# The gates' columns of the first projection computed inside the time mixing, three matmuls at a time

## The edit

- The first projection makes only the recurrence's columns. While it does, each of the first 11 tiles of x's high and low part is stored to DRAM (`x_parts`).
- The time mixing makes the gates' columns: 3 chunks of 512 columns x 11 tiles = 33 pieces, each of 8 turns of three matmuls. A step of the time mixing holds 16 turns, placed between its parts on TensorE; ScalarE loads x's parts and the weights, makes the weights' high part and copies a finished piece from PSUM; VectorE makes the weights' low part.
- To free one PSUM bank for the turns, u moves into the recurrence's banks, the products of group 1 into banks 1 and 4, the turned r into bank 1, and one mask of group 1 is made before the blocks of two instead of after them.

```diff
-CW_REC, CW_GATE, CW_ODD = REC_W // 8, GATE_W // 6, AW
+CW_REC, CW_GATE, CW_ODD = REC_W // 8, GATE_W // 3, AW
 # project_in, sync engine, for each tile n
+                if parts_out is not None and n < X_TILES:
+                    sp.wait_ge(s["x_split"], n + 1)
+                    for j, part in enumerate((x_high, x_low)):
+                        sp.dma_start(parts_out[n, :, j, :, 0:rows], part[:, :, lo:lo + rows].bitcast(FP32)).then_inc(s["parts_stored"], 16)
 # time_mix
-        PREP, S_BANK, U_BANK, R_BANK = 2, 3, 5, 6
+        PREP, S_BANK, G_BANK, R_BANK = 2, 3, 5, 6
+        U_AT = GW
+        turn_bank = {"b": PREP, "z": S_BANK, "k": S_BANK + 1, "r": 1}
+        a_bank = lambda g, h: 1 + 3 * h if g else 2 + h
+        PIECES = [(c, t) for c in range(GATE_W // CW_GATE) for t in range(X_TILES)]
+        TURNS = KD * len(PIECES)
+        A_STEP = KD * SLOTS
 # vector engine, before the steps and at a change of chunk
+            def low_gw(c, k):
+                i = KD * c + k
+                dve.wait_ge(s["gw_high"], i + 1)
+                v.tensor_tensor(gw_low[:, k, :], gw[:, i % GW_RING, :], gw_high[:, k, :].bitcast(FP32), ALU.subtract).then_inc(s["gw_low"], 1)
...
-                     (mask_zb, t + 1, 0), (blocks_of_two, t + 1, 0), (mask_zb, t + 1, 1), (blocks_of_two, t + 1, 1),
+                     (mask_zb, t + 1, 0), (blocks_of_two, t + 1, 0), (mask_zb, t + 1, 1), (masks, t + 1, 1, 0), (blocks_of_two, t + 1, 1),
 # scalar engine
+            def load_gx(n):
+                t, slot = PIECES[n][1], n % SLOTS
+                act.dma_start(gx[:, slot, :, :, 0:x_rows(t)].bitcast(FP32), x_parts[t][:, :, :, 0:x_rows(t)]).then_inc(s[f"gx{slot}"], 16)
+            def gate_turns(t, *slots):
+                for i in slots:
...
+                    n, k = divmod(turn, KD)
+                    if k == KD - 1:
+                        act.wait_ge(s["g_mm"], turn + 1)
+                        a.copy(gstage[0:rows, n % SLOTS, :], bank[G_BANK][0:rows, :]).then_inc(s["g_out"], 1)
+                        if n + SLOTS < len(PIECES):
+                            load_gx(n + SLOTS)
+                    if switch(turn):
+                        act.wait_ge(s["g_mm"], turn + 1)
+                        high_gw(*switch(turn))
+            for k in range(KD):
+                high_gw(0, k)
 # tensor engine
+            def gate_turns(t, *slots):
+                for i in slots:
...
+                    if k == 0:
+                        pe.wait_ge(s[f"gx{slot}"], 16 * (n // SLOTS + 1))
+                        if n:
+                            pe.wait_ge(s["g_out"], n)
+                    if tile == 0:
+                        pe.wait_ge(s["gw_low"], KD * c + k + 1)
+                    for j, (x, w) in enumerate(((0, gw_high), (0, gw_low), (1, gw_high))):
+                        m = mm(bank[G_BANK][0:rows, :], gx[:, slot, x, k, 0:rows], w[:, k, :],
+                               start=(k == 0 and j == 0), stop=(k == KD - 1 and j == 2))
+                    m.then_inc(s["g_mm"], 1)
...
+                run([(rec, t - 1, 0, "values"), (blocks_of_two, t, 0), (blocks_of_two, t, 1), (gate_turns, t, 0), (rec, t - 1, 0, 0), (gate_turns, t, 1),
+                     (level_y, t, 1), (gate_turns, t, 2), (level_tx, t, 1),
+                     (prep_cum, t + 1), (rec, t - 1, 0, 1), (gate_turns, t, 3), (level_y, t, 2), (prep_pend, t + 1), (gate_turns, t, 4), (level_tx, t, 2),
+                     (rec, t - 1, 0, 2), (gate_turns, t, 5), (prep_lora_T, t + 2), (gate_turns, t, 6, 7), (rec, t - 1, 0, 3), (level_y, t, 3), (prep_w, t + 2),
+                     (rec, t - 1, 1, "values"), (gate_turns, t, 8), (level_tx, t, 3),
+                     (rec, t - 1, 1, 0), (gate_turns, t, 9), (level_y, t, 4), (prep_a, t + 2), (rec, t - 1, 1, 1), (gate_turns, t, 10), (level_tx, t, 4),
+                     (rec, t - 1, 1, 2), (gate_turns, t, 11),
+                     (level_y, t, 5), (turn, t + 1, "b"), (rec, t - 1, 1, 3), (gate_turns, t, 12), (turn, t + 1, "z"), (level_tx, t, 5),
+                     (gate_turns, t, 13), (turn, t + 1, "k"), (gate_turns, t, 14), (turn, t + 1, "r"), (gate_turns, t, 15),
+                     (products, t + 1, 0), (products, t + 1, 1)])
 # decoder_step
-            project_in(nc, "ei", x_high, x_low, chunks(a["w_rec"], CW_REC, rec_tiles) + chunks(a["w_gate"], CW_GATE, gate_tiles), even_in,
-                       x_source=a["xT"], ident=ident, pad_rows=pad_rows)
+            project_in(nc, "ei", x_high, x_low, chunks(a["w_rec"], CW_REC, rec_tiles), even_in,
+                       x_source=a["xT"], ident=ident, pad_rows=pad_rows, parts_out=x_parts)
```

More of the change, by code:

```diff
@@ L94, in _, with project_in @@
                         sp.sem_clear(sem)
-def project_in(nc, ph, x_high, x_low, chunks, kept, x_source=None, ident=None, pad_rows=(), few=None):
+def project_in(nc, ph, x_high, x_low, chunks, kept, x_source=None, ident=None, pad_rows=(), few=None, parts_out=None):
     NB = 6
@@ L122, in project_in @@
         s = Sems(nc, ctx, ph, "one ident_zero ident w_high w0_high w0_low w_split tile_done even_out odd_out "
-                              "x_high x_split x_loaded0 x_loaded1 " + " ".join(f"stored{i}" for i in range(NB)), kept)
+                              "x_high x_split x_loaded0 x_loaded1 parts_stored " + " ".join(f"stored{i}" for i in range(NB)), kept)
         block = ctx.enter_context(nc.Block())
@@ L400, in time_mix @@
         rhs, U = sb("rhs", [P, GW]), sb("U", [P, GW])
+        part = lambda name, shape: ctx.enter_context(nc.sbuf_tensor(f"em_{name}", shape, FP32R))
+        gx = part("gx", [P, SLOTS, 2, KD, P])
+        gw_high, gw_low = part("gw_high", [P, KD, CW_GATE]), part("gw_low", [P, KD, CW_GATE])
+        gw = sb("gw", [P, GW_RING, CW_GATE])
+        gstage = sb("gstage", [P, SLOTS, CW_GATE])
         S = sb("S", [P, 4, GW])
@@ L444, in tx_count, with switch @@
             return 2 * (LEVELS * t + lv) + g + 1
-        turn_bank = {"b": PREP, "z": S_BANK, "k": S_BANK + 1, "r": U_BANK}
+        turn_bank = {"b": PREP, "z": S_BANK, "k": S_BANK + 1, "r": 1}
+        a_bank = lambda g, h: 1 + 3 * h if g else 2 + h
+        a_pair = lambda g: psum[:, 1:5:3, :] if g else psum[:, 2:4, :]
         STEPS = NT + 2
+        PIECES = [(c, t) for c in range(GATE_W // CW_GATE) for t in range(X_TILES)]
+        TURNS = KD * len(PIECES)
+        A_STEP = KD * SLOTS
+        def switch(turn):
+            n, k = divmod(turn, KD)
+            return (PIECES[n][0] + 1, k) if n + 1 < len(PIECES) and PIECES[n + 1][0] != PIECES[n][0] else None
         def run(parts):
@@ L490, in sides, with store_gates @@
                                dram[e_rows[e], :].rearrange("p (q h v) -> p q h v", q=2, h=2)[:, :, h, :])
+            def store_gates(n):
+                c, t = PIECES[n]
+                sp.wait_ge(s["g_out"], n + 1)
+                sp.dma_start(gates_out[t * P:t * P + x_rows(t), c * CW_GATE:(c + 1) * CW_GATE], gstage[0:x_rows(t), n % SLOTS, :])\
+                    .then_inc(s[f"g_stored{n % SLOTS}"], 16)
             load(0)
@@ L509, in _ @@
             for t in range(STEPS):
+                for n in range(SLOTS * t - SLOTS, SLOTS * t):
+                    if 0 <= n < len(PIECES):
+                        store_gates(n)
                 if t == 1:
@@ L521, in _ @@
                 sp.wait_ge(s[f"stored{b}"], 32 * len(range(b, NT, SLOTS)))
+                sp.wait_ge(s[f"g_stored{b}"], 16 * len(range(b, len(PIECES), SLOTS)))
             sp.wait_ge(s["state_out"], 16 * (2 + 2 * 4))
@@ L704, in mask_zb, with masks @@
                 dve.wait_ge(s["a_mm"], 2 * t + g + 1)
-                src = psum[:, 2 + 2 * g:4 + 2 * g, :].rearrange("p h (l k i) -> p l h k i", l=2, k=4)[:, :, :, ZB, :]
+                src = a_pair(g).rearrange("p h (l k i) -> p l h k i", l=2, k=4)[:, :, :, ZB, :]
                 v.tensor_tensor(AM[:, t % SLOTS, group[g], ZB, :].rearrange("p (l h) i -> p l h i", h=2), src,
                                 c_kinds[:, ZB].unsqueeze(1).unsqueeze(1).broadcast_to([P, 2, 2, CHUNK]), ALU.mult).then_inc(s["zb_in"], 1)
-            def masks(t, g):
-                for h in range(2):
-                    src = bank[2 + 2 * g + h].rearrange("p (l k i) -> p l k i", l=2, k=4)
+            def masks(t, g, *of):
+                for h in of:
+                    src = bank[a_bank(g, h)].rearrange("p (l k i) -> p l k i", l=2, k=4)
                     v.tensor_tensor(AM[:, t % SLOTS, HP * g + h:HP * g + HP:2, RB:, :], src[:, :, RB:, :],
@@ L730, in level, with turned_w @@
                                     each(c_off[lv - 1], HP), ALU.mult).then_inc(s["ym"], 1)
+            def low_gw(c, k):
+                i = KD * c + k
+                dve.wait_ge(s["gw_high"], i + 1)
+                v.tensor_tensor(gw_low[:, k, :], gw[:, i % GW_RING, :], gw_high[:, k, :].bitcast(FP32), ALU.subtract).then_inc(s["gw_low"], 1)
+            def turned_w(t, *slots):
+                for i in slots:
```

(87 more changed lines are left out.)

22 lines of the change are left out of this document (11 added, 11 removed).

## The computation

```python
def even_mix(x, shift_prev, s0, conv_prev, w_in, w_out, rw, conv_w):
    p = x @ w_in
    pA, zA, pB, zB = jnp.split(p, [...], axis=-1)
    yA, shift_new, s_new = rwkv7_mix(pA, shift_prev, s0, *rw)      # the time mixing
    yB, conv_new = short_conv_mix(pB, conv_prev, conv_w)           # b * conv(c * h)
    y = jnp.concatenate([yA * jax.nn.silu(zA), yB * jax.nn.silu(zB)], axis=-1) @ w_out
    return y, shift_new, s_new, conv_new
```

## Where the time went without the edit

| what | value |
|---|---|
| time, median of 3 runs | 2365.03 us (2364.68 to 2365.41) |
| span of the profiled execution, slowest core | 2371.5 us (cores: 2342.8 to 2371.5) |
| TensorE matmuls busy, share of the span | 1884.4 us, 79% |
| VectorE / ScalarE / GpSimd busy | 825.7 / 411.9 / 886.1 us |
| mean granted TensorE clock, die 0 / die 1 | 0.890 / 0.895 |
| first projection (ei) | from 0 to about 727 us |
| time mixing (em) | from about 740 to about 1480 us |

### Its profile

One profiled execution on the slowest core, in us unless ns is written; L12 is line 12 of the kernel. 1 busy time (PEld: TensorE's weight loads), 2 busy tenths in 40 slices (PEclk: granted clock), 3 DMA queues, 4 the chain that ended last, 5 costly groups with the idle time before them and its releaser, 6 DMA issues. The chain is left out here.

```text
span 2371.5 us, 49478 instructions; the slowest of 8 cores (2342.8 to 2371.5 us)
## 1 busy us (share of the span) xinstructions
PE 1884.4 (79%) x22061; PEld 1594.2 (67%) x22061; DVE 825.7 (35%) x1463; ACT 411.9 (17%) x873; POOL 886.1 (37%) x487
## 2 busy tenths in 40 slices
PE   4999999999993657878788888088968999963354
PEld 4999999999992546777777777034436777752221
DVE  3200000000001627878887876144441000041224
ACT  2100000000000212333333333011211000031210
POOL 3111111113314515656565653366632557400102
PEclk9999999999996768998989899598878999976777
DMA  7411122112214491121212110654513333248422
GB/s 195 131 65 51 66 68 68 64 63 82 81 44 105 104 162 40 41 65 41 65 40 65 40 41 12 179 189 151 158 30 123 112 111 108 76 121 178 148 87 73
DMA packets 112795, 215.98 MB, mean 91 GB/s; under 512 B 14508, under 2 KB 64356, under 8 KB 112408
## 3 DMA queue, kind: packets, MB, share of 16 engines
q1 hardware_dynamic: 102448, 171.26, 26.6%
q0 software_dynamic: 10112, 41.53, 5.3%
q10 hardware_dynamic: 24, 0.02, 0.0%
HBM read 161.94 MB, written 69.26 MB: 97 GB/s over the span
## 5 line engine op out<-in xcount | busy, mean ns | idle before, releaser
L196 PE MATMUL ei_ps<-ei_w_high,x_high 128*128 128x336 f32 (+4 forms) x1616 | 493.3, 305 | 30.0 <-DVEq L240 23.1
L196 PE MATMUL ei_ps<-ei_w_high,x_low 128*128 128x336 f32 (+4 forms) x1616 | 493.8, 306 | 0.0
L196 PE MATMUL ei_ps<-ei_w_low,x_high 128*128 128x336 f32 (+4 forms) x1616 | 493.4, 305 | 0.0
L196 PEld LDWEIGHTS ei_ps<-ei_w_high,x_high 128*128 128x128 f32 (+2 forms) x1616 | 296.4, 183 | 32.4 <-DVEq L240 23.1
L196 PEld LDWEIGHTS ei_ps<-ei_w_low,x_high 128*128 128x128 f32 (+2 forms) x1616 | 296.7, 184 | 1.8
L196 PEld LDWEIGHTS ei_ps<-ei_w_high,x_low 128*128 128x128 f32 (+2 forms) x1616 | 295.8, 183 | 1.8
L225 DVE COPY ei_stage<-ei_ps 128x336 f32<-128x336 f32 (+4 forms) x101 | 48.3, 479 | 587.3 <-PE ei_ps L196 587.3
L161 POOL TENSOR_TENSOR ei_w_high<-ei_w,ei_one 128x2688 fp32r<-128x2688 f32 (+1 forms) x13 | 54.2, 4166 | 505.9 <-PE ei_ps L196 497.4
L1164 PE MATMUL eo_b<-eo_w,eo_yT 128*128 128x512 f32 (+1 forms) x352 | 178.1, 671 | 8.7 <-ACT eo_yT L1279 8.7
L196 PE MATMUL oi_ps<-oi_w_high,x_high 128*128 128x512 f32 (+1 forms) x352 | 142.7, 405 | 6.1 <-POOL oi_w_low L164 6.1
L225 ACT COPY ei_stage<-ei_ps 128x336 f32<-128x336 f32 (+4 forms) x101 | 42.1, 416 | 599.3 <-PE ei_ps L196 599.3
(11 more groups left out here) (269 smaller groups left out, 3254.0 us busy)
## 6 DMA issues: line engine op xcount, KB each, us to landing
oi_w<-in_odd_w_in POOLq DMA_DIRECT2D x10, 2048.0 KB, 9.9
s_p<-ei_stage SPq DMA_DIRECT2D x120, 168.0 KB
eo_taps<-s_p SPq DMA_DIRECT2D x30, 512.0 KB, 8.9
em_cur<-s_p SPq DMA_DIRECT2D x32, 384.0 KB, 5.4
em_prv<-s_p SPq DMA_DIRECT2D x32, 384.0 KB, 7.2
ei_w<-in_w_rec POOLq DMA_DIRECT2D x8, 1344.0 KB, 8.5
s_p<-oi_stage SPq DMA_DIRECT2D x42, 256.0 KB, 2.0
out_kv_sample<-in_cache SPq DMA_DIRECT2D x1, 8160.0 KB
```

The lines of the kernel that those rows point to most:

```text
L196: mm = nc.tensor.matmul(ps[n % NB][0:rows, 0:cw], x[:, k, lo:lo + rows], y[:, b, k, 0:cw], start=(k == 0 and i == 0), stop=(k == KD - 1 an ...
```

## A guess before measuring

TensorE, never idle in the first projection, was taken as the bound, so only idle time filled by turns could gain: -186 + 123 + 12 + 8 + 28 = -15 us, and 5 us from the clock, giving 2345 us; range 2295 to 2392 us.

## Measured

Change in run time: +2.7%.

The changed kernel takes 2436.87 us (median of 4 runs, 2417.38 to 2487.28) against 2365.22 us of the kernel before on the same chip: a ratio of 1.0273, with a 95% interval of 1.0222 to 1.0324. It is slower. The profiled executions span 2371.5 us before and 2415.4 us after on their slowest cores; the mean over the eight cores goes from 2355.4 to 2402.8 us. The profiled run is the fastest of the changed kernel; the median of the three in the ratio is 2427.33 us, 62 us above the kernel before, so some 15 us of the difference are not in the ledgers.

The account below looks back on a forecast made before the run.

Parts of the forecast that it names:

- What leaves the first projection: 186 us, less 28 us for storing x's parts: First projection: 1584 gates' matmuls leave, saving 186 us; 11 MB of stores of x's parts add 28 us.
- A turn costs 0.71 us: Time-mixing steps: each of 264 turns of 512-column matmuls takes 0.71 us, 16 of them 11.3 us a step.
- 3.4 us of idle time in a step can be filled: Time-mixing step: of 6.7 us TensorE idle, about 3.4 us can be filled by turns.
- The clock gives back 5 us in all: Loose half of a step, granted clock 0.84 against 0.99: turns keep TensorE busier, 5 us regained in all.
- No turn stands in the wait for the blocks of two: Time-mixing step: about 3.2 us of idle is TensorE's wait for VectorE's blocks of two, where no turn is placed.
- The mask ahead of the blocks of two adds 0.5 us: Time-mixing step: one mask now put ahead of the blocks of two, about 0.5 us.
- 8 us ahead of the first step: Before the first time-mixing step: eight weight pieces loaded and split, 8 us.
- The steps held up by the copy of the attention caches hide most of their turns, 12 us for the two: Time-mixing steps starved by the copy of the caches: they hide most of their turns, adding 12 us.
- The sum: Whole kernel: -186 + 123 + 12 + 8 + 28 = -15 us, the 123 us for some 14.5 ordinary steps.
- The way to the other side that the forecast named: Time mixing: turns fill nothing, only push back waits on VectorE and ScalarE, 195 us, time 2410 us; slower had 0.33.

## Review

### Why the prediction was wrong

The forecast was 2345 us, faster than before; the kernel got slower by 2.7%. The main cause: 792 matmuls that took 186 us as a stream in the first projection cost more among the small matmuls of the time mixing than the idle time they fill. They stand there in turns of three, 16 turns a step. In an ordinary step the 16 turns cost 14.7 us, all else on TensorE gives back 4.5 us, and the tail grows by 2.4 us, that is the stretch from the products of the next tile to the end of its blocks of two, in which TensorE waits for VectorE. A step goes from 39.8 to 52.4 us, and all steps together grow by 195 us, while the first projection got only 164 us shorter. With 44 of the 48 matmuls of a step left out the step is 42.4 us.

- **What leaves the first projection: 186 us, less 28 us for storing x's parts.** Right. It ends 163.6 us earlier, so by difference the stores cost 22.8 us; no run left them out. The forecast read its 28 us from the slack in the DMA's share, and the changed kernel moves 269 to 286 GB/s between 60 and 80 us, with TensorE busy 57 and 73% of the time instead of 100%.
- **A turn costs 0.71 us.** This is the first term that was mis-sized. The duration came from a stream of equal matmuls. Alone between groups of 64x64 matmuls a turn takes 0.89 us, on the mean of all 16 a step 0.92 us, which is 3.4 us a step more. About 0.8 us of these 3.4 is the clock: the first two turns stand behind the long wait, at a granted clock of 0.50, and take 1.58 and 1.18 us; with that wait all but taken away by moving GpSimd's token shift the same 16 turns took 13.9 us. The rest is the price of standing alone. With eight turns in a row the same matmuls take 0.71 us each again. Which part of TensorE's work makes that price wasn't taken apart.
- **3.4 us of idle time in a step can be filled.** Nearly right: TensorE's idle time outside the tail fell from 3.0 to 0.1 us a step. The 4.5 us that came back hold 1.6 us more. They fit with the clock: TensorE's time at half clock outside the turns and the tail fell from 5.9 to 1.2 us a step.
- **The clock gives back 5 us in all.** Not seen. An ordinary step has 7.6 us at half clock before and 7.3 us after. The mean clock of the steps rises from 0.90 to 0.93 only because the same 7.3 us stand in a longer step, now in the tail and under the first two turns.
- **No turn stands in the wait for the blocks of two.** Right, and it was a dear choice. With five turns a step moved there the ratio to the kernel before is 1.0078, with eight 0.9964: the eight took 5.7 us, the stretch that holds them was no longer than without them, and the step fell from 52.4 to 47.4 us. The forecast saw the wait and priced it as 3.2 us that are not filled; it did not ask what the turns cost that stand elsewhere at a time when TensorE waits for nothing.
- **The mask ahead of the blocks of two adds 0.5 us.** This is the second term that was mis-sized, and its mechanism failed too. The tail grew by 2.4 us, and cutting the mask to two elements left it at 10.2 us. What fills it is VectorE standing still beside GpSimd. A step's second half got longer on TensorE, while GpSimd's token shift still begins 11.4 us after GpSimd's last operation on r; so it now begins 6.3 us ahead of the first product instead of 2.6 us behind it, and catches VectorE's operations for both groups of blocks instead of one. From the products to the second group of blocks GpSimd was busy for 5.0 of 7.1 us before the change, and is for all 9.0 us after it. With the shift put last on GpSimd, and so no GpSimd work left in the tail, the tail falls from 10.2 to 4.8 us and the step to 46.5 us, and the fastest run is 2361.41 us against 2382.92 us of the kernel before on that chip. With most turns left out the tail is 10.4 us, and there the shift begins 1.0 us behind the first product, early enough to hold up the first group; why even that step's products come 1.7 us later after the operation on r stays open.
- **8 us ahead of the first step.** This is the third term that was mis-sized. It was 24.7 us: 10.0 us because 2.75 MB of new loads are issued beside those that the shift waits for (issuing them later brings the 39.0 us ahead of the time mixing's first matmul back to 29.9), and 14.7 us ahead of the first blocks of two, where TensorE waits up to 15.2 us while ScalarE and VectorE split eight weight pieces in a row.
- **The steps held up by the copy of the attention caches hide most of their turns, 12 us for the two.** Right: 8.0 and 3.1 us.
- **The sum.** Forecast for the steps: 135 us; measured 194.9. Some 3.4 + 1.9 - 1.1 us more than forecast in each of 14.5 ordinary steps is 61 us, the prologue 17 us more, the stores 5 us less. In mean spans the forecast was 20 us down, the 5 us for the clock included, and the kernel came out 47.5 us up; what lies behind the time mixing took 8.6 us less, which is within what it differs by between executions. The way to the other side that the forecast named (2410 us, the turns fill nothing) is nearer to the measured time, but by the wrong mechanism: they do fill 2.9 us a step.

That GpSimd and VectorE hold each other up is also what the Trainium skill says, in "SBUF — State Buffer", section "SBUF: two separate sides": GpSimd shares a pair of ports with some kinds of VectorE operations, those with two SBUF inputs among them, and the pair is taken whole for one instruction while the other engine waits. This case agrees: a VectorE operation of 0.42 us took 3.43 us beside a GpSimd operation of 3.46 us, and 0.42 us again once the shift was moved.

### What to carry to other kernels

Work that fills waits has to be placed by the wait: find in the timeline where the engine stands still, and for how long, and put a row of that length exactly there; a piece put elsewhere costs its time in full where nothing waits. Here a turn cost 0.92 us in place of 0.71, of which 0.28 us came back: a matmul's price in a stream is not its price between others, and just behind a long wait it is paid at the low clock. When a stage is stretched on one engine, look at what the others do at fixed delays, and which of their long operations now lie over the critical stretch. A wait that is put down to VectorE may be GpSimd's: compare the length of the same VectorE operation at two places in the step.

### What the runs showed of the hardware

Three matmuls of 512 columns (128x128 weights) take 0.71 us in a row of their kind and 0.89 us between groups of 64x64 matmuls at the same full clock, and the group ahead of them takes about 0.1 us longer to get out of the way (0.61 us for 16 small matmuls ahead of a turn, 0.52 us ahead of another small group in the run with eight turns in the wait).

A VectorE operation on 128x512 elements takes 0.42 us alone and 3.43 us beside GpSimd's shift. Not every operation is held up: in the changed kernel the masks that read a PSUM bank (128x256) take 0.40 to 0.43 us in all 272 cases on the eight cores, while the operation of the same size with two SBUF inputs that stands between them takes 0.41 to 3.37 us.

The granted clock of the ordinary steps is 0.90 before and 0.93 after the change, with 7.6 and 7.3 us a step at half clock (1.2 GHz). It is 0.98 with eight turns in the long wait (0.3 us at half clock) and 0.99 with that wait taken away (0.7 us): it is the long wait for the blocks of two, behind which the first matmuls run at 0.50, that brings the clock down.
